# Steps of four streams of a hybrid decoder layer ordered by written tables in place of an even credit

## What was changed

Three schedules are written out as strings of digits. A digit says how many steps of the second stream are taken before the next step of the first one, and `woven` does it. `SAMPLE_STEPS` places the sample's branch steps among those of group 0 (one table for the whole branch, in place of `together` and two rates). `DENSE_PARTS` places the dense parts among the branch steps of groups 1 to 3. `CHAIN_STEPS` places the six chain steps of a tile among the 14 tile steps of the next tile, where `together` took them in turn from the first step on. The weights of the yields are dropped. One wait for the sample's v projection is added on GpSimd ahead of the load of `csts`. Instructions, tiles and arithmetic stay as they are.

Summed by stage (branch steps of norm, HGRN-2 projections, HGRN-2 rest, h1, first tile, tiles with chains, last chain, post) the tables hold: for period 1 9, 9, 13, 17, 10, 28, 7, 12; for period 2 12, 5, 13, 22, 12, 28, 0, 13; for period 3 13, 4, 13, 22, 13, 21, 7, 12; for the sample beside group 0 4, 10, 10, 5, 3, 42, 6, 14.

```diff
--- before.py
+++ after.py
@@ -187,49 +187,50 @@
             except StopIteration:
                 alive.remove(g)
         if alive:
-            yield 1.4
-
-
-def beside(main, extra, rate, behind=0):
-
-    credit = 0.0
-    for k, _ in enumerate(main):
-        if k >= behind:
-            credit += rate
-        while credit >= 1.0:
+            yield
+
+
+def to_end(steps):
+
+    yield from steps
+    yield
+
+
+def woven(main, extra, counts):
+
+    *before, after = map(int, counts)
+    main = to_end(main)
+    for n in before:
+        for _ in range(n):
             next(extra, None)
-            credit -= 1.0
-    for _ in extra:
+            yield
+        next(main)
+        yield
+    for _ in range(after):
+        next(extra, None)
+        yield
+
+
+SAMPLE_STEPS = ("000040000041001300000100000110100200", "000102110010000110100000100001010000", "010000001011012002013000200002020020", "010001002000220022011103000001010110", "0110201102024101210100")
+DENSE_PARTS = {
+    1: ("000111311110010011001020110200010100", "100220301001101100001243002150111001", "001000021001011000010000000100101012", "110101000000001011102101000010001100", "0111102101000102302021"),
+    2: ("010213211111100000010000010300011110", "000100400110110100001215072005111100", "011100010110102110000010100001011011", "200000000110000110010010000010101001", "1000000011010201202012"),
+    3: ("210013211230000000000000010300000110", "100210400011010110001115220513211110", "010001111102010010000000000001010102", "011100000000001001001110000000010000", "01011112010102012020300"),
+}
+CHAIN_STEPS = (
+    ("2011300000000000", "2101110000100000", "0112100100010000"),
+    ("0111000010001101", "0112110000010000", "2101010100100000"),
+    ("0111000101000110", "0111010101000010", "0111010101100000"),
+    ("0010110100010110", "0120100000100101", "1110000010100110"),
+)
+
+
+def first_period(branch, a, s):
+
+    beside = to_end(branch(s))
+    for _ in woven(branch(a), beside, "".join(SAMPLE_STEPS)):
         pass
-
-
-HGRN_PROJECTIONS = 17
-STATE_RATE, STATE_BEHIND = 0.25, 10
-RWKV_RATE = 0.8
-
-
-def first_period(norm, hgrn, h1, rwkv, a, s):
-
-
-    for _ in together(norm(a), norm(s)):
-        pass
-    ha, hs = hgrn(a), hgrn(s)
-    for _ in together(itertools.islice(ha, HGRN_PROJECTIONS), itertools.islice(hs, HGRN_PROJECTIONS)):
-        pass
-    beside(itertools.chain(ha, h1(a)), hs, STATE_RATE, STATE_BEHIND)
-    beside(rwkv(a), itertools.chain(h1(s), rwkv(s)), RWKV_RATE)
-
-
-def run_period(branch, dense, gates):
-
-
-    credit, parts = 0.0, itertools.chain(dense, gates)
-    for room in branch:
-        credit += (room or 1.0) * DENSE_PER_PART
-        while credit >= 1.0:
-            next(parts, None)
-            credit -= 1.0
-    for _ in dense:
+    for _ in beside:
         pass
 
 
@@ -237,16 +238,17 @@
 
     early = iter(())
     for b in range(1, NBLK):
-        parts = itertools.chain(early, dense(g[b - 1]))
-        early = gates(g[b])
-        run_period(branch(g[b]), parts, early)
+        parts, early, ahead = to_end(dense(g[b - 1])), to_end(gates(g[b])), early
+        for _ in woven(branch(g[b]), itertools.chain(ahead, parts, early), "".join(DENSE_PARTS[b])):
+            pass
+        for _ in parts:
+            pass
     for _ in early:
         pass
     for _ in together(dense(g[NBLK - 1]), dense(g[SAMPLE])):
         pass
 
 
-DENSE_PER_PART = 0.59
 NORM_PARTS = 6
...
                     e.dma_start(out=sh_p, in_=N.hf[127:128, :]).then_inc(*land("o_shp"))
                 if b == 0:
                     e.wait_ge(*on("v_mm", 0, 3))
+                    e.wait_ge(*on("v_mm", SAMPLE, 0))
                     e.wait_ge(*on("kept3"))
                     e.dma_start(out=HB[SAMPLE].csts, in_=csts_d).then_inc(*land("csts_h"))
...
                     m = e.matmul(pst[K.x[s % 2]][:, 0:n], w[:, k, j * 128:(j + 1) * 128], h[:, k, 0:n], start=k == 0, stop=k == 7)
                 m.then_inc(*inc(("f_mm", "q_mm", "g_mm")[p], b, j))
-                yield 1.5
+                yield
             e.wait_ge(*x_in(b, 3))
...
         def pe_rwkv(e, g):
-            yield 2.0
+            yield
             yield from pe_tile(e, g, 0)
             if g.is_s:
                 yield from pe_sample_state(e, g)
             else:
                 for i in range(1, 4):
-                    yield from together(pe_chain(e, g, i - 1), pe_tile(e, g, i))
+                    yield from woven(pe_tile(e, g, i), to_end(pe_chain(e, g, i - 1)), CHAIN_STEPS[g.id][i - 1])
                 yield from pe_chain(e, g, 3)
-            yield 2.0
+            yield
             yield from pe_post(e, g)
             if g.id == 3:
                 e.wait_ge(*on("oTb", 3, 3))
...
             for name in ("cst", "zero"):
                 e.wait_ge(*on(name))
-            first_period(*(functools.partial(f, e) for f in (pe_norm, pe_hgrn, pe_h1, pe_rwkv)), GR[0], GR[SAMPLE])
+            first_period(functools.partial(pe_branch, e), GR[0], GR[SAMPLE])
             later_periods(*(functools.partial(f, e) for f in (pe_branch, pe_gates, pe_dense)), GR)
 
...
```

More of the change, by code:

```diff
@@ L774, in pe_hgrn @@
                     m.then_inc(*inc("v_mm", b, j))
-                yield 1.2
+                yield
             e.wait_ge(*on("hg_dve.kt", b, 3))
@@ L882, in pe_h1 @@
                 project(i)
-                yield 0.8
+                yield
             for i in range(6, 10):
@@ L1525, in act_rwkv @@
                 for i in range(1, 4):
-                    yield from together(act_chain(e, g, i - 1), act_tile(e, g, i))
+                    yield from woven(act_tile(e, g, i), to_end(act_chain(e, g, i - 1)), CHAIN_STEPS[g.id][i - 1])
                 yield from act_chain(e, g, 3)
-            yield 2.0
+            yield
             yield from act_post(e, g)
@@ L1610, in act @@
             e.wait_ge(*on("lb_dve.consts"))
-            first_period(*(functools.partial(f, e) for f in (act_norm, act_hgrn, act_h1, act_rwkv)), GR[0], GR[SAMPLE])
+            first_period(functools.partial(act_branch, e), GR[0], GR[SAMPLE])
             later_periods(*(functools.partial(f, e) for f in (act_branch, act_gates, act_dense)), GR)
@@ L1877, in dve_rwkv @@
                 for i in range(1, 4):
-                    yield from together(dve_chain(e, g, i - 1), dve_tile(e, g, i))
+                    yield from woven(dve_tile(e, g, i), to_end(dve_chain(e, g, i - 1)), CHAIN_STEPS[g.id][i - 1])
                 yield from dve_chain(e, g, 3)
-            yield 2.0
+            yield
             yield from dve_post(e, g)
@@ L1972, in dve @@
                 e.wait_ge(*on(name))
-            first_period(*(functools.partial(f, e) for f in (dve_norm, dve_hgrn, dve_h1, dve_rwkv)), GR[0], GR[SAMPLE])
+            first_period(functools.partial(dve_branch, e), GR[0], GR[SAMPLE])
             later_periods(*(functools.partial(f, e) for f in (dve_branch, dve_gates, dve_dense)), GR)
```

## The program it belongs to

```python
def _layer(x, h_prev, s_a, s_b, lb, ...):
    h = _rmsnorm(x, norm_mix_g)
    u = jnp.einsum('btd,dc->btc', h, w_in)          # 1024 -> 2048 + 1792 + 2048 columns
    u_a = u[..., :A_COLS]
    u_b = u[..., A_COLS:A_COLS + B_COLS]
    u_g = u[..., A_COLS + B_COLS:]
    u_b_prev = h_prev @ w_in[:, A_COLS:A_COLS + B_COLS]
    o_a, s_a_new = _hgrn2_branch(u_a, ...)          # 4 heads, state 128x128, chunks of 64
    o_b, s_b_new = _rwkv7_branch(u_b, u_b_prev, ...) # 8 heads, state 64x64, delta-style update
    y_a = o_a.astype(x.dtype) @ w_a_out
    y_b = o_b.astype(x.dtype) @ w_b_out
    gate_a = jax.nn.sigmoid(u_g[..., :D_MODEL])
    gate_b = jax.nn.sigmoid(u_g[..., D_MODEL:])
    x = x + (gate_a * y_a + gate_b * y_b) @ w_out
    h2 = _rmsnorm(x, norm_mlp_g)
    x = x + jnp.square(jax.nn.relu(h2 @ w_up)) @ w_down   # 1024 -> 4096 -> 1024
    return x, h[:, -1, :], s_a_new, s_b_new
...
# one layer for x_prompt (8 x 2048 tokens) and one for x_sample (128 x 4 tokens, with states),
# then a final RMSNorm; the new states are returned too
```

## Where the time went without the edit

| | us |
|---|---|
| median of 3 runs | 1792.23 |
| lowest, highest | 1789.19, 1854.36 |
| span of the profiled execution, slowest core | 1787.4 |
| spans of its 8 cores | 1761.9 to 1787.4 |
| TensorE matmul busy | 1474.6 (83%) |
| VectorE busy | 843.7 (47%) |
| ScalarE busy | 743.5 (42%) |
| chain that ended last: TensorE, VectorE, ScalarE | 63%, 14%, 12% |
| mean of one dense matmul, 128x512 (L1237) | 0.398 |
| mean of one VectorE eviction in the MLP, 128x512 (L1936) | 0.689 |
| granted TensorE clock in 60 us windows, 180 to 360 us | 0.50 to 0.53 of full |
| granted TensorE clock in 60 us windows, 420 to 1560 us | 0.82 to 1.00 of full |

### Its profile

How to read it: one execution, slowest core, us unless ns; L and a number is a source line. 1 busy time by engine, 2 the same in 40 slices (tenths; PEclk the granted TensorE clock), 3 DMA queues, 4 the chain that set the end, 5 groups by cost and what they waited for, 6 DMA issues and landing times.

```text
span 1787.4 us, 33556 instructions; the slowest of 8 cores (1761.9 to 1787.4 us)
## 1 busy us (share of the span) xinstructions
PE 1474.6 (83%) x13424; PEld 737.9 (41%) x13424; DVE 843.7 (47%) x1517; ACT 743.5 (42%) x1360; POOL 47.5 (3%) x92
## 2 busy tenths in 40 slices
PE   3667576788979788998888899988877899998996
PEld 2322466643434344534333454333333454344442
DVE  2466752434264834443468344334566344443232
ACT  3635545124365433344666334346374233323121
POOL 1000000000000000010000000010000000000000
PEclk9777555568988899999989899989989999898998
DMA  9966701145983457553322122235211122261331
GB/s 204 191 186 144 189 26 20 25 124 145 208 200 96 140 114 188 152 186 118 130 94 96 48 96 96 83 136 173 92 71 48 57 111 72 99 247 71 119 142 53
DMA packets 60837, 214.15 MB, mean 120 GB/s; under 512 B 20624, under 2 KB 29200, under 8 KB 44176
## 3 DMA queue, kind: packets, MB, share of 16 engines
q1 hardware_dynamic: 44384, 126.19, 20.7%
q0 software_dynamic: 12272, 58.56, 15.7%
q10 hardware_dynamic: 4032, 27.26, 4.5%
HBM read 198.13 MB, written 48.44 MB: 138 GB/s over the span
## 4 chain that ended last, share of the span: by engine, by line
PE 63%; DVE 14%; ACT 12%; issue 7%; DMA 3%; ACTq 0%; SPq 0%; DVEq 0%; POOL 0%; POOLq 0%
PE ps L1253 14%; PE ps L1237 11%; PE ps L764 5%; PE ps L1161 4%; PE ps L878 4%; PE ps L1215 3%; PE ps L1204 2%; PE ps L975 1%; PE ps L1106 1%; PE ps L951 1%; PE ps L1052 1%; PE ps L856 1%; DMA sb_xring<-wbfx 1%; PE ps L1041 1%; PE ps L847 1%
## 5 line engine op out<-in xcount | busy, mean ns | idle before, releaser
L1237 PE MATMUL ps<-sb_hT,sb_yring 128*128 128x512 bf16 x1024 | 258.1, 398 | 2.7 <-DVE sb_arx L1796 1.8
L1253 PE MATMUL ps<-sb_yring,sb_ary 128*128 128x512 bf16 x1024 | 246.7, 390 | 4.9 <-DVE sb_arx L1796 4.8
L1936 DVE TENSOR_TENSOR sb_ary<-sb_ary 128x512 bf16<-128x512 f32 x128 | 87.9, 689 | 159.2 <-ACT sb_ary L1591 159.2
L1591 ACT ACTIVATE sb_ary<-ps 128x512 f32<-128x512 f32 x128 | 76.0, 596 | 195.1 <-PE ps L1237 194.8
L1253 PEld LDWEIGHTS ps<-sb_yring,sb_ary 128*128 128x128 bf16 x1024 | 95.6, 99 | 121.2 <-issue 23.6
L1237 PEld LDWEIGHTS ps<-sb_hT,sb_yring 128*128 128x128 bf16 x1024 | 94.7, 102 | 118.9 <-issue 31.9
L1161 PE MATMUL ps<-sb_hT,sb_yring 128*128 128x512 bf16 x512 | 129.0, 402 | 6.7 <-DMA sb_yring<-wbf 2.5
L1910 DVE SCALAR_TENSOR_TENSOR sb_ary<-sb_ary,ps 128x512 f32<-128x512 f32 x64 | 43.9, 687 | 155.8 <-PE ps L1204 144.9
L1947 DVE TENSOR_TENSOR sb_ary<-sb_ary,ps 128x512 f32<-128x512 f32 x64 | 43.9, 687 | 138.4 <-PE ps L1253 138.4
L1796 DVE TENSOR_TENSOR sb_arx<-ps,sb_arx 128x512 bf16<-128x512 f32 x80 | 55.0, 687 | 81.1 <-PE ps L975 80.7
L764 PE MATMUL ps<-sb_hT,sb_xring 128*128 128x512 bf16 x352 | 86.3, 391 | 7.5 <-ACT sb_hT L1283 3.9
(11 more groups left out here) (414 smaller groups left out, 2468.4 us busy)
## 6 DMA issues: line engine op xcount, KB each, us to landing
sb_yring<-wbf SPq DMA_DIRECT2D x54, 1024.0 KB, 4.9
sb_xring<-wbfx ACTq DMA_DIRECT2D x24, 1024.0 KB, 5.7
sb_yring<-wy POOLq DMA_DIRECT2D x18, 1024.0 KB, 11.5
wbf<-sb_yring SPq DMA_DIRECT2D x18, 1024.0 KB, 5.1
sb_yring<-wbf SPq DMA_DIRECT2D x24, 768.0 KB, 6.3
sb_ary<-xp POOLq DMA_DIRECT2D x16, 512.0 KB, 5.8
y_p<-sb_ary POOLq DMA_DIRECT2D x16, 512.0 KB, 4.9
sb_yring<-wy POOLq DMA_DIRECT2D x8, 768.0 KB, 9.0
```

What stands on the lines that cost most here:

```text
L1237: m = e.matmul(p, wu[:, k, (fb % 4) * 128:(fb % 4 + 1) * 128], h[:, k, 0:n], start=k == 0, stop=k == 7)
L1253: m = e.matmul(p, M.aT[:, k, i * 128:i * 128 + r], wd[k // 8][:, k % 8, :], start=k == 0, stop=k == 15)
L1591: e.activation(M.rl[s % 2][:, 0:n], pst[next(bank)][:, 0:n], AF.Relu)._wait_ge(*on("up_mm", b, s)).then_inc(*inc("rl", b, s))
L1936: e.tensor_tensor(M.aT[:, s % 16, 0:n], rl, rl, ALU.mult)._wait_ge(*on("rl", b, s)).then_inc(*inc("aT", b, s))
```

## On the chip

Faster: a run takes 6.7% less time than it did.

The kernel after took 1668.46 us (median of 4 runs, 1665.59 to 1671.24) against 1791.39 us for the kernel before in the same comparison: a ratio of 0.9326, 95% interval 0.9308 to 0.9344.

The account below looks back on a forecast made before the run. The prediction took TensorE (83% busy, 63% of the chain that ended last) to bound the kernel. Long waits 20, clock 8 and first period 12 made 40 us, from 1792 to 1752 us, 8 times in 10 between 1714 and 1790.

Parts of the forecast that it names:

- Long waits: Periods 1 to 3: of TensorE's waits at the RWKV-7 projections' end (17.4 us) and norm (8.6), some 20 us go.
- Short waits: Many short TensorE waits in the inverse steps (21.8 us together) stay about as they are: less filler, chain steps spread more.
- The clock: Denser matmul issue in three places like the 960 us window (granted clock 0.83) gives back about 8 us.
- The first period: Sample projections behind the prompt's, in TensorE's waits at L829 and L781, and spaced state steps: 12 us less.
- the two waits named: TensorE's first-period waits of 15.1 us at L829 and 11.1 us at L781.
- The tail: The last stage, of dense parts alone, isn't touched; no gain was counted there.
- The other side: Bunched dense evictions delay some 200 short VectorE and ScalarE steps by 0.25 us each: about 1800 us.

## Afterwards

### Why the prediction was wrong

The kernel was forecast at 1752 us, 40 us faster, and came out at 1668.5 us, 123 us faster. The direction and the place were right, the size was off by a factor of three.

The main cause, shown: dense parts (pieces of the gates, projections and MLP, mostly eight matmuls each) now stand in the numbers and at the places that cover TensorE's single waits in the branches of groups 1 to 3. With the dense tables alone, the chain steps in turns and the sample's steps by rates, the kernel took 1724.4 us, 66 us less than before; with the sample table added 1702.1 us, and with the chain table too, which makes the kernel after, 1668.5 us. So the gain of 122 us is 66 + 22 + 34 in this order. It hangs on the places of the dense parts: with the dense tables moved by two branch steps and the rest of the change kept the kernel took 1816.8 us; with their numbers per stage kept and only spread evenly inside each stage, 1756.6 us; with an even credit, 1790.8 us. Each engine takes its instructions in the order written, so a part that stands behind a waiting matmul isn't run in its wait, and one that stands ahead of it is. One example: before the first tile of group 2, two parts stood ahead of the transposes and TensorE then sat for 6.05 us; with five it doesn't wait there at all.

Point by point:

- **Long waits, "some 20 of 26 us to go".** Right in place, and all 26.0 us went (17.4 us ahead of the first tile, 8.6 at the norm). What failed was to take these two for the whole. A part of "eight matmuls of 0.398 us" also covers less than 8 x 0.398 = 3.2 us, since these matmuls overlap: eight took 1.89 us, and forty 8.81 us, so that a wait of 6 us takes three to five parts. The windows less TensorE's busy time say how idle it was in each stage of periods 1 to 3, summed over the periods:

| stage of the branch | before | after | stage totals kept, spread evenly |
|---|---|---|---|
| HGRN-2 projections | 0.0 | 6.6 | 1.0 |
| rest of HGRN-2 | 38.9 | 20.9 | 48.8 |
| RWKV-7 projections | 13.1 | 2.4 | 0.0 |
| first tile | 43.7 | 11.6 | 24.2 |
| tiles with chains | 32.5 | 34.0 | 58.9 |
| post stage (periods 1 and 2) | 17.5 | 1.4 | 12.1 |
| sum | 145.7 | 76.9 | 145.0 |

  So 68.8 us of idle time went and not 20. I had read two rows of the waits, where the stages' windows held 146 us. The edges of the stages are good to some 3 us. Spread evenly inside the stages, the same numbers of parts left TensorE as idle here as before.

- **Short waits, "to stay about as they are".** This was the step that failed most. The waits of the first tile and the post stage went with the long ones. In the tile and chain stretches the idle time did stay (32.5 and 34.0 us), but with 77 parts in them in place of about 104; the stretches themselves shrank from some 370 us to some 320 us in all. The 27 parts that left them found room in other waits. With the parts spread evenly inside the stages, these stretches idle for 58.9 us at the same number of parts.

- **The clock, "about 8 us".** The same 13,424 matmuls are busy for 35.9 us less on the slowest cores (33.4 by the medians over the eight). This term was mis-sized by a factor of four. It rested on full windows running at 1.00, which not all do: before, the 35 us from 1188 us on, all busy, ran at 0.92. The mean granted clock of the slowest core rose from 0.865 to 0.879; period 2 went from 0.93 to 0.96 and period 3 from 0.93 to 0.97. A wait costs twice: it is idle itself, and the matmuls behind it are slower. Eight dense matmuls took 2.95 us behind a wait of 7.32 us and 1.89 us elsewhere. The Trainium skill, "TensorE: Matmul & The Clock Gate", section "What's actually happening", says that the gate sets the clock by how busy TensorE has been lately, 1.2 GHz when idle and 2.4 GHz when busy. This case's traces agree: granted 0.69 of full around the wait of 6.05 us, 1.00 at the same place when it is filled.

- **The first period, "12 us less", from two waits.** The size was about right: both branches are done, and the first dense matmul starts, at 395.4 us in place of 410.3, and TensorE is idle up to there for 12.7 us less. The reason was not: the two waits named are 19.7 and 8.2 us where they were 15.1 and 11.1, 1.7 us more together. The largest part of the gain that the rows show is the wait ahead of the first tile, 8.3 us before and 0.9 after. That the size came out is luck. TensorE still ran there at a granted clock near half for some 180 us.

- **The tail, "not touched".** From the post stage of group 3 to the end it is 22 us shorter, because the even credit had left parts over: its weights add up to some 99.5 parts a period, the tables take 105. This is no gain in itself, as these parts are only run earlier: with 105 parts a period by an even credit, and the chain and sample tables kept, the kernel took 1790.8 us.

- **The other side, "bunches of evictions delay the short VectorE and ScalarE steps, 1800 us".** It did not come with these tables, and the two engines were as busy as before (845.6 and 741.9 us). A bunch in the wrong place does cost that much: two steps later, the same bunches gave 1816.8 us, though it isn't shown that it was by delayed VectorE and ScalarE steps.

- **The chain table (six chain steps of a tile spaced among the steps of the next).** I gave it nothing of its own. With the dense tables it is worth 34 us (1702.1 with the chain steps in turns, 1668.5 after). Under an even credit it costs: in the stretches where tiles and chains are woven, TensorE was idle for 32 us before, 52 us with the chain steps spaced and dense parts by an even credit, 53 us with the chain steps in turns and the dense tables, and 34 us with both tables. Each table alone makes these stretches worse, and the two together don't. This is also why the kernel with an even credit and the rest of the change kept took 1790.8 us, no less than the kernel before: the first period's gain (first dense matmul at 393 us in place of 410) was lost again in these stretches.

The step that failed is thus the sizing of the idle time and of the clock: 20 us of waits and 8 us of clock were forecast for periods 1 to 3, and TensorE's idle time fell there by 68.8 us and its busy time in all by 35.9 us. Beyond the two long waits 43 us of idle time went, where the forecast had the rest stay; the chain table, put at nothing, has 34 us of the whole gain.

What stays open is how the first period's 15 us divide exactly: the run that took the sample table out did not restore the old order exactly (first dense matmul at 416.1 us over the medians of the cores, before 412.5). It also wasn't tried how much of the 148 us of the shift comes from TensorE's own waits and how much from bunches that delay VectorE and ScalarE.

### What to carry to other kernels

Filler in an in-order stream is worth what stands directly ahead of a wait, in an amount that matches it. With all else of the change in place, the same filler by an even credit gave the time of the kernel before (1790.8 us), and two steps off it gave 1816.8 us. To size such a change, and this is what the forecast missed, sum the engine's idle time by stage (window less busy time), not the two longest rows of the waits, and add what the clock loses behind each wait. When one order is written by table, treat tables that interact as one: spacing the chain steps won 34 us beside the dense tables and, beside an even credit, left the chain stretches 20 us more idle.

The Trainium skill, "Perfetto Trace Analysis", section "Optimization Strategy", advises to find the gaps on the engine that bounds the kernel, to see what each waits for, and to interleave regimes whose busiest engines differ. Both kernels here interleave; 123 us lay in where.

### What the runs showed of the hardware

I had not expected a table moved by two steps to lose more (148 us) than the tables had gained (123 us). Between the two profiled spans (1815.3 and 1664.0 us), 58.3 us are the same matmuls running longer: 1497.0 us busy at a mean granted clock of 0.850, against 1438.7 us at 0.879. The other 93.0 us are idle time. In the kernel before, a first-tile wait of 6.05 us cost the next eight dense matmuls about 1 us (2.83 us in place of 1.76 to 1.89).
